# One stage for stick-breaking attention and the last SwiGLU FFN, with one weight ring

### Which function is being tuned?

```python
def swiglu(x, w_in, w_out):                      # w_in 1024 x 5632, w_out 2816 x 1024
    gate, up = jnp.split(x @ w_in, 2, axis=-1)
    return (jax.nn.silu(gate) * up) @ w_out

def stick_breaking_mixer(h, w_qkv, w_out):       # 16 heads of 64, blocks of 128 queries
...
        z = jnp.einsum("bqhd,bkhd->bhqk", qb, kb).astype(jnp.float32) * scale
        mask = k_pos[None, :] < q_pos[:, None]
        log_1m = jnp.where(mask, jax.nn.log_sigmoid(-z), 0.0)
        between = lax.cumsum(log_1m, axis=3, reverse=True) - log_1m
        att = jnp.where(mask, jnp.exp(jax.nn.log_sigmoid(z) + between), 0.0)
        outs.append(jnp.einsum("bhqk,bkhd->bqhd", att.astype(vb.dtype), vb))
...
    return o @ w_out

def macaron_layer(x, mixer, ...):
    x = x + FFN_HALF * rmsnorm(swiglu(rmsnorm(x, ffn1_pre_g), ffn1_w_in, ffn1_w_out), ffn1_post_g)
    x = x + rmsnorm(mixer(rmsnorm(x, mix_pre_g)), mix_post_g)
    x = x + FFN_HALF * rmsnorm(swiglu(rmsnorm(x, ffn2_pre_g), ffn2_w_in, ffn2_w_out), ffn2_post_g)
    return x
```

### What was edited?

The barrier between attention and the last FFN goes, and that FFN runs by quarters of 512 tokens. The side list of quarter g+1 of attention (`phase`) now holds the output projection and post-norm of quarter g, the projections of the quarter after, and then the whole FFN of quarter g: groups of three gate products, three Silu, three up products, then 24 down products. `SIDE_RATE` says how many side steps go with one unit; a step that is already due elsewhere (`while ... step()`) is forced. The FFN of the fourth quarter follows the attention. Projections, FFN and output projection share three PSUM banks and one ring of 11 weight tiles (`tiles`); the scores keep two pairs of banks. Queries go through DRAM, the attention output has one buffer, and the output is stored by quarter.

```diff
--- before.py
+++ after.py
...
+NSLOT = 11
+GATES = [(0, 1, 2), (3, 4, 5), (6, 7, 8), (9, 10, 11), (12, 13, 14), (15, 16, 17), (18, 19), (20, 21)]
+DOWN3 = [(0, 8), (8, 16), (16, 22)]
+SIDE_RATE = (1.9, 1.9, 1.3, 0.9)
+def weave(work, others, every):
+    out, others = [], list(others)
+    for n, st in enumerate(work):
+        if n % every == 0 and others:
+            out.extend(others.pop(0))
+        out.append(st)
+    for group in others:
+        out.extend(group)
+    return out
...
 def mixer1_order(k):
...
+    def norm_x(g, who, user, gain, before):
+        n, steps = norm("x", g, who, user)
+        k.HT_FREE[n] = (gain, before)
+        (k.HT_N if gain == k.GMIX[1] else k.HF_N)[g] = n
+        k.AN_USE.append(("aht", n))
+        return steps + [[("ht", n, 0)], [("ht", n, 1)]]
...
+    def ffn(g):
+        out = []
+        for js in GATES:
+            out.extend(("gate", g, j) for j in js)
+            out.extend(("silu", g, j) for j in js)
+            out.extend(("up", g, j) for j in js)
         for dc in range(8):
...
+            out.extend(("down", g, dc, part, len(users)) for part in range(3))
+        return out
...
+    def slow(groups, pause):
+        out = []
+        for group in groups:
+            out.extend(group)
+            out.extend([None] * pause)
+        return out
...
+    def phase(g):
+        out = []
+        ht_of = ("pq", (g, 7))
+        if 1 <= g <= 2:
+            out += weave(oprojs(g - 1), norm_x(g + 1, "pool", None, k.GMIX[1], ("up", (g - 2, NJ - 1)) if g == 2 else ht_of), 2)
+            user = len(users)
+            y = norm_y(g - 1, "pool", k.GMIX[1] + 1)
+            x = norm_x(g - 1, "pool", user, k.GPRE[3], ("pq", (g + 1, 7)))
+            out += weave(projections(g + 1), y + x[:3], 2)
+            out += slow(x[3:], 1)
+        elif g == 3:
+            out += oprojs(2)
+            user = len(users)
+            out += slow(norm_y(2, "pool", k.GMIX[1] + 1), 2)
+            out += slow(norm_x(2, "pool", user, k.GPRE[3], ("up", (1, NJ - 1))), 2)
+        elif g == 4:
+            out += oprojs(3)
+            user = len(users)
+            out += slow(norm_y(3, "act", k.GMIX[1] + 1), 0)
+            out += slow(norm_x(3, "act", user, k.GPRE[3], ("up", (2, NJ - 1))), 0)
+        if g >= 1:
+            out += ffn(g - 1)
+            out += slow(norm_y(g - 1, "act" if g == 4 else "pool", k.GPOST[3]), 0 if g == 4 else 2)
+        return out
...
+    start = slow(norm_x(0, "act", None, k.GMIX[1], None), 0)
+    first = projections(0)
+    out = start + first[:6]
+    side = first[6:] + slow(norm_x(1, "pool", None, k.GMIX[1], ("pq", (0, 7))), 1) + projections(1)
+    for g in range(3):
+        side += [("over", g)] + phase(g + 1)
+    side = iter(side)
+    held, over = [None], set()
     def step():
...
+        st = held[0] if held[0] is not None else next(side, ("end",))
+        held[0] = st if st is not None and (st[0] == "end" or (st[0] == "over" and st[1] not in over)) else None
+        if st is not None and st[0] == "over" and st[1] in over:
+            return step()
+        if st is not None and held[0] is None:
             out.append(st)
...
+        return held[0] is None
+    credit = 0.0
+    out.extend([("kv", 0, 0), ("kv", 0, 1), ("qk", 0), ("e", 0), ("ln", 0), ("qk", 1)])
+    for i, (g, hp, kt) in enumerate(AUNITS):
+        last = i + 1 == len(AUNITS)
+        out.extend([("tri", i), ("acc", i)])
+        if not last:
+            out.append(("e", i + 1))
+        credit += SIDE_RATE[g]
+        if credit >= 1.0:
+            credit -= 1.0
+            step()
+        out.append(("att", i))
+        if not last:
+            out.append(("ln", i + 1))
+        if i + 2 < len(AUNITS):
+            out.append(("qk", i + 2))
+        out.append(("av", i))
+        if kt == 0:
+            while g > 0 and not any(st[:3] == ("oproj", g - 1, 7) for st in out if st[0] == "oproj"):
+                step()
+            out.append(("otev", g, hp))
+            if hp == 7:
+                over.add(g)
+            g2, hp2 = (g, hp + 2) if hp < 6 else (g + 1, hp - 6)
+            if g2 < 4:
+                while ("pq", g2, hp2) not in out:
                     step()
...
+                out.append(("kv", g2, hp2))
+        while credit >= 1.0:
+            credit -= 1.0
             step()
...
+    while step():
+        pass
+    out += phase(4)
+    out = [st for st in out if st is not None]
+    n, gone = 0, None
+    fills = []
     for st in out:
...
+        key = emptied = None
+        if st[0] in ("pv", "pk", "pq", "gate", "up"):
+            key, emptied = st, ({"gate": "silu3", "up": "gated3"}.get(st[0], st[0] + "ev"), st[1:])
+        elif st[0] == "oproj":
+            key, emptied = st[:3], ("yev", (st[3], st[2]))
+        elif st[0] == "down" and st[3] == 0:
+            key, emptied = st[:3], ("yev", (st[4], st[2]))
+        elif st[0] == "astat" and st[2] == 0:
+            key, emptied = st[:2], ("arms", st[1])
+        if key is not None:
+            k.BANK[key] = (5 + len(fills) % 3, fills[-3] if len(fills) >= 3 else None)
+            fills.append(emptied)
+    k.YUSER = users
+    return tiles(k, out)
...
+def tiles(k, out):
+    at, last = 0, [None] * NSLOT
+    loads = {}
+    for pos, st in enumerate(out):
+        if st[0] == "pv" and st[3] == 0:
+            key, size, done = st[:3], 2, ("pv", (st[1], st[2], 1))
+        elif st[0] in ("pk", "pq", "gate", "up"):
+            key, size, done = st, 1, (st[0], st[1:])
+        elif st[0] == "oproj":
+            key, size, done = st[:3], 1, ("oproj", st[1:3])
+        elif st[0] == "down":
+            key, size, done = st[:4], 1, ("down", st[1:4])
+        else:
+            if st[0] == "pv":
+                for slot in range(*k.TILE[st[:3]][1:]):
+                    last[slot] = (last[slot][0], pos)
+            continue
+        if at + size > NSLOT:
+            at = 0
+        free = [last[slot] for slot in range(at, at + size) if last[slot] is not None]
+        t = len(k.TILE)
+        k.TILE[key] = (t, at, at + size)
+        loads.setdefault(max((p for _, p in free), default=-1), []).append(
+            ("ldw", key, [d for n, (d, _) in enumerate(free) if d not in [x for x, _ in free[:n]]]))
+        for slot in range(at, at + size):
+            last[slot] = (done, pos)
+        at = (at + size) % NSLOT
+    merged = loads.get(-1, [])[:]
+    for pos, st in enumerate(out):
+        merged.append(st)
+        merged.extend(loads.get(pos, []))
+    return merged
...
+        elif st[0] == "post" and k.YUSER[k.AN[st[1]][3]][2] == k.GPOST[3]:
+            _, n, d2 = st
+            _, g, _, user = k.AN[n]
+            sp.wait_ge(*k.s("aadd")((user, d2)))
+            for kc in (2 * d2, 2 * d2 + 1):
+                nc.sync.dma_start(out=k.outT[kc * 128:(kc + 1) * 128, g * 512:(g + 1) * 512],
+                                  in_=k.XT[:, kc, g * 512:(g + 1) * 512]).then_inc(*k.s("out").inc("all", 16))
...
+            for name, done in freed:
+                pool.wait_ge(*k.s("t_" + name)(done))
+            src = {"pv": lambda: k.wv_d[key[2]], "pk": lambda: k.wk_d[key[2]], "pq": lambda: k.wq_d[key[2]],
+                   "oproj": lambda: k.wo1_d[key[2]], "gate": lambda: k.wgate_d[key[2]], "up": lambda: k.wup_d[key[2]],
+                   "down": lambda: k.wdown_d[key[2]][:, DOWN3[key[3]][0] * 128:DOWN3[key[3]][1] * 128]}[key[0]]()
+            size = (DOWN3[key[3]][1] - DOWN3[key[3]][0]) * 128 if key[0] == "down" else (end - slot) * 1024
+            nc.gpsimd.dma_start(out=k.WS[:, slot * 1024:slot * 1024 + size], in_=src).then_inc(*k.s(f"ws{slot}").inc(t, 16))
...
+        elif kind == "down":
+            _, g, dc, part, user = st
+            j0, j1 = DOWN3[part]
+            w = weights(st[:4]).rearrange("p (j c) -> p j c", c=128)
+            bank = ring(st[:3]) if part == 0 else k.P8[:, k.BANK[st[:3]][0], :]
+            pe.wait_ge(*k.s("gated3")((g, j1 - 1)))
+            for j in range(j0, j1):
+                m = mm(bank, lhsT=w[:, j - j0, :], rhs=k.ACTT3[:, j, :], start=(j == 0), stop=(j == NJ - 1))
+            m.then_inc(*k.s("t_down").inc((g, dc, part)))
...
-            z = 2 * (i % 3)
+            z = 2 * (i % 2)
             pe.wait_ge(*k.s(f"kld{hp % 2}")(g * 8 + hp))
-            pe.wait_ge(*k.s("pqev")((g, hp)))
-            if i >= 3:
-                pe.wait_ge(*k.s("att")(i - 3))
+            pe.wait_ge(*k.s(f"qld{hp % 2}")(g * 8 + hp))
+            if i >= 2:
+                pe.wait_ge(*k.s("att")(i - 2))
...
+        elif kind == "silu":
+            _, g, j = st
+            i = g * NJ + j
+            act.wait_ge(*k.s("t_gate")((g, j)))
+            if i >= 3:
+                act.wait_ge(*k.s("gated3")(((i - 3) // NJ, (i - 3) % NJ)))
+            f(out=k.SG3[i % 3][:, :], in_=k.P8[:, k.BANK[("gate", g, j)][0], :],
+              func=AF.Silu).then_inc(*k.s("silu3").inc((g, j)))
...
+        elif kind == "up":
+            _, g, j = st
```

(138 more changed lines are left out.)

196 lines of the change are left out of this document (103 added, 93 removed).

### What did one profiled run look like?

How to read it: one execution, slowest core, us unless ns; L and a number is a source line. 1 busy time by engine, 2 the same in 40 slices (tenths; PEclk the granted TensorE clock), 3 DMA queues, 4 the chain that set the end, 5 groups by cost and what they waited for, 6 DMA issues and landing times.

```text
span 3880.0 us, 61602 instructions; the slowest of 8 cores (3868.2 to 3880.0 us)
## 1 busy us (share of the span) xinstructions
PE 3175.9 (82%) x22181; PEld 1476.2 (38%) x22500; DVE 1788.1 (46%) x2794; ACT 1774.9 (46%) x2243; POOL 517.7 (13%) x663
## 2 busy tenths in 40 slices
PE   6999955477776699999999967779788755499997
PEld 2444422155554244444444423334233211144443
DVE  2234265466765423433435143566666665413423
ACT  2313146566563423231322214578899999313221
POOL 0000022243442000000000100120200100000000
PEclk9999977687876899999999988989999999799998
DMA  5446450000003135444545435435222200144543
GB/s 137 78 74 126 68 109 1 9 3 3 3 3 93 29 61 86 72 76 77 79 69 82 75 50 99 92 67 107 54 57 62 53 24 12 30 70 76 110 90 84
DMA packets 109016, 247.37 MB, mean 64 GB/s; under 512 B 28208, under 2 KB 34864, under 8 KB 108720
## 3 DMA queue, kind: packets, MB, share of 16 engines
q0 software_dynamic: 58336, 180.38, 29.1%
q1 hardware_dynamic: 50384, 63.02, 5.1%
HBM read 398.55 MB, written 25.17 MB: 109 GB/s over the span
## 4 chain that ended last, share of the span: by engine, by line
PE 67%; DVE 10%; ACT 10%; issue 9%; DMA 2%; POOL 1%; DVEq 0%; SPq 0%; ACTq 0%; POOLq 0%
PE ps L270 16%; PE ps L275 16%; PE ps L290 15%; PE ps L1005 3%; ACT ATT L1115 3%; PE ps L1399 3%; ACT E L1097 2%; PE ps L1431 2%; DVE ACC L1202 2%; PE ps L996 2%; PE ps L747 1%; PE ps L1013 1%; PE ps L1050 1%; PE ps L215 1%; PE ps L1042 1%
## 5 line engine op out<-in xcount | busy, mean ns | idle before, releaser
L356 DVE TENSOR_TENSOR ACTT<-SG,ps 128x512 bf16<-128x512 f32 x352 | 241.9, 687 | 1038.9 <-PE ps L275 967.7
L317 ACT ACTIVATE SG<-ps 128x512 f32<-128x512 f32 x352 | 210.0, 597 | 1041.1 <-PE ps L270 1024.4
L270 PE MATMUL ps<-HT,WIN 128*128 128x512 bf16 x2761 | 665.1, 381 | 13.9 <-DVE HT L343 11.1
L275 PE MATMUL ps<-HT,WIN 128*128 128x512 bf16 x2759 | 663.2, 380 | 3.1
L290 PE MATMUL ps<-ACTT,WOUT 128*128 128x512 bf16 x2760 | 607.3, 379 | 2.9
L270 PEld LDWEIGHTS ps<-HT,WIN 128*128 128x128 bf16 x2816 | 276.4, 98 | 347.5 <-issue 18.8
L275 PEld LDWEIGHTS ps<-HT,WIN 128*128 128x128 bf16 x2816 | 276.6, 98 | 335.6 <-issue 6.0
L290 PEld LDWEIGHTS ps<-ACTT,WOUT 128*128 128x128 bf16 x2816 | 275.6, 98 | 332.2
L1115 ACT ACTIVATE ATT<-ps 128x1024 bf16<-128x1024 f32 (+1 forms) x288 | 277.8, 965 | 82.1 <-PE ps L1050 81.7
L1107 ACT ACTIVATE SP<-E 128x1024 bf16<-128x1024 f32 (+1 forms) x288 | 290.5, 1009 | 40.1 <-DVE ACCB L1209 0.4
L1097 ACT ACTIVATE E<-ps 128x1024 f32<-128x1024 f32 (+1 forms) x288 | 279.2, 970 | 46.7 <-PE ps L1033 46.7
(11 more groups left out here) (248 smaller groups left out, 3792.8 us busy)
## 6 DMA issues: line engine op xcount, KB each, us to landing
WIN<-l_ffn_w_in POOLq DMA_DIRECT2D x176, 512.0 KB, 6.1
WOUT<-l_ffn_w_out POOLq DMA_DIRECT2D x128, 352.0 KB, 5.3
WQ<-l_w_qk POOLq DMA_DIRECT2D x32, 512.0 KB, 5.3
XT<-xT SPq DMA_DIRECT2D x32, 256.0 KB, 9.1
xt_spill<-XT SPq DMA_DIRECT2D x32, 256.0 KB, 2.3
XT<-xt_spill SPq DMA_DIRECT2D x32, 256.0 KB, 5.3
WQ<-l_w_v POOLq DMA_DIRECT2D x16, 512.0 KB, 5.9
WOS<-l_w_out POOLq DMA_DIRECT2D x32, 256.0 KB, 3.8
```

What stands on the lines that cost most here:

```text
L270: m = mm(k.PS[i % 2][:, :], lhsT=win[:, kc, 0:128], rhs=ht[:, kc, cols], start=(kc == 0), stop=(kc == 7))
L275: m = mm(k.PS[2 + i % 2][:, :], lhsT=win[:, kc, 128:256], rhs=ht[:, kc, cols], start=(kc == 0), stop=(kc == 7))
L317: nc.scalar.activation(out=k.SG[i % 2][:, :], in_=k.PS[i % 2][:, :], func=AF.Silu).then_inc(*k.s("silu").inc(i))
L356: nc.vector.tensor_tensor(out=k.ACTT[:, jj, sb * 512:(sb + 1) * 512], in0=k.SG[i % 2][:, :], in1=k.PS[2 + i % 2][:, :], op=ALU.mult).then_ ...
```

### What were the times without the change?

| | us |
|---|---|
| time, median of 3 runs | 3907.8 |
| time, lowest and highest | 3887.14, 4107.15 |
| time of the profiled execution | 3881.01 |
| span of its slowest core (core 6) | 3880.0 |
| spans of all cores | 3868.2 to 3880.0 |
| TensorE busy (matmuls) | 3175.9 (82%) |
| VectorE busy | 1788.1 (46%) |
| ScalarE busy | 1774.9 (46%) |
| GpSimd busy | 517.7 (13%) |

### Faster or slower?

The kernel now needs 6.3% more time.

The changed kernel takes 4132.98 us at the lowest of five runs, against 3884.82 us at the lowest of four before. In some executions the cores of one die run longer at a lower granted clock, and the ratios leave these executions out. The ratio is 1.0627 (95% interval 1.0568 to 1.0685), slower by 6.3%. The forecast was 4000 us with a range of 3885 to 4110 us: the direction was right and the size was less than half of what was measured.

A forecast was written before the change was run, and what follows sets the result against it. The prediction took ScalarE to set the pace in attention and TensorE to be full in the last FFN. Its terms, -347 + 190 + 180 + 95 = +118 us on runs near 3885, gave about 4000 us, range 3885 to 4110.

The forecast's parts named there:

- FFN work: Stretch behind attention: the FFN of three quarters, 1584 matmuls at 0.22 us, leaves it, -347 us.
- bursts: First head pair of quarters 2 and 3, plus drained remainder: about 740 matmuls and norm waits, ScalarE nearly idle, +190 us.
- Silu with table loads: ScalarE in attention: about 57 lone Silu between Exp and Ln, 3.2 us each with two table loads, +180 us.
- delayed scores: Between a unit's tri and next scores: side product, two score buffers; 0.5 us for some 190 steps, +95 us.
- Who sets the pace: Attention: ScalarE sets the pace, Ln and both Exp filling 794 of 880 us; TensorE is 56% busy late in it.
- Clock left at zero: Whole kernel: clock, like DMA and VectorE (60% busy), is left at zero in the sum.
- The rival of the prediction: Attention: loads and side products share waits, second and third terms about 50 us together, some 3780 us; over 2% faster 0.13.

### Why the prediction had the direction right and the size wrong

The prediction took 347 us of FFN work away from the stretch behind attention and set 190 us of bursts, 180 us of Silu with table loads and 95 us of delayed scores against it: +118 us. Measured are some 250 us, 260 in the profiled executions.

**The main cause.** The woven FFN costs attention more than it takes off the end. The part behind attention shrank from 562 to 256 us, and attention grew from 964 to 1530 us. The 566 us fall into three parts, each the difference of two traces: 163 us when only the buffers and the order of a unit were changed and the FFN stayed outside (964 to 1128 us), 188 us for the FFN's own steps without table loads (1128 to 1315 us, with Square, whose table is always loaded, in place of Silu), and 215 us for the table loads (1315 to 1530 us). So 306 us off the end for 188 us more in attention would be a gain of 118 us, if the parts stand apart; table loads and unit structure, 378 us together, turn it into a loss of 260 us. The table loads are the largest single cost: without them the kernel was at 1.014 of the time before, with them at 1.063.

Set beside the prediction's four terms, the traces give this account:

| us | forecast | in the traces |
|---|---|---|
| FFN work gone from behind attention | -347 | -377 (562 to 185 us, where the rates leave nothing to drain) |
| two forced bursts and the drained remainder | +190 | +218 (147 in attention, 71 behind it) |
| Silu with its two loads | +180 | +252 (215, and 62 x 0.60 = 37 for the function itself, an estimate) |
| scores delayed, two pairs of banks | +95 | +163 with no FFN step in attention, and 4 left over |

The 147 us are what the first pair of heads of quarters 2 and 3 takes more with Square and the weave (126 and 117 us) than with the FFN outside (46 and 51 us). Nearly all of the 188 us are thus bursts (147) and the function itself (37): outside of the bursts the woven products cost next to nothing by themselves, at the rates of the change. The two terms that carry the miss are Silu with its loads and the delayed scores.

**Who sets the pace, and that loads would lie on its path: right, and undersized.** The prediction's 794 of 880 us for ScalarE adds up instructions that overlap; by stretch the engine was busy for 755 of these 880 us, which leaves it the engine that sets the pace. The prediction priced each of 57 woven Silu at 3.2 us, 0.60 us and two loads of 1.28 us, from the loads that the last FFN already showed. The trace has 62 of them, 3.21 us each in the timeline, with 124 loads. Taking the loads away won 215 us of attention for 159 us of loads. The other 56 us are put down to what stands behind a load: in the timeline TensorE stood 3.29 us before the next scores and its next pair of tri matmuls took 1.03 in place of 0.59 us, and without the loads the granted clock of attention rose from 0.83 to 0.92. The prediction had no term for that. Grouping the Silu of a group, 44 loads in place of 124, won 100 us and still computes the reference.

The Trainium skill, "ScalarE: Activation LUTs", section "Rules for kernel authors", says to do all functions of one table set before switching. The weave breaks that rule at every Silu, and the runs agree with it: 124 loads cost 215 us of attention. The Trainium skill, on the same page in "What ACT_TABLE_LOAD costs", puts a switch at 1283 ns of load and some 1380 ns of drain. Here the load is 1.28 us and no second part stands beside it: the load starts at 3644.79 us, 0.01 us after the Exp ahead of it ended, and the Silu starts 1.30 us later. The measurement decides.

**Bursts: counts and price near what they took.** Forced steps and remainder hold 730 matmuls by the program's order, forecast as 740. They were priced at 190 us and took 218 us. Much less can be won back: with rates that remove both the kernel is 75 us (by the ratios) to 87 us (by the lowest runs) faster, as the same products cost time where they went instead. Attention got only 21 us shorter.

**Delayed scores: the step that failed.** The prediction saw that two pairs of score banks replace three, and charged 0.5 us to each of 190 new side products, 95 us. But the cost is not one of the new side products: 163 us came with no FFN step in attention. A unit without any side step took 3.29 us in place of 3.03, with ScalarE waiting 0.41 us for the sums over later keys, since with two pairs the second Exp has to run in its own unit, or the next scores wait. And the same unit took 4.32 us where TensorE was at its 1.2 GHz level. The two pairs of banks alone, in the old kernel with its old order, made it 10% slower, attention 1355 us.

**Clock left at zero: wrong.** The granted clock of attention was 0.94 before, 0.83 after, 0.87 with the FFN apart and 0.92 with Square in place of Silu. At the lower level the chain from Ln over tri to the second Exp is longer, and with two pairs of banks nothing hides it: 4.32 against 3.29 us a unit. What brings the level down in a given stretch is not shown. The same unit, with the same wait of 1.32 us of TensorE for the second Exp, ran at both levels in one trace.

**The rival of the prediction,** that loads and side products fall into each other's waits and the kernel ends near 3780 us, is refuted: issuing the Silu of a group together won 100 us of attention for 103 us of loads fewer. Even without loads and bursts the kernel only reached 1.003 of the time before.

What stays open: the 163 us were not split by runs into the two pairs of banks, the new order of a unit and the rest of what stayed in that run (one attention-output buffer, shared ring of weights, queries through DRAM, other rates of the side steps). The trace points at the banks: up to the last unit TensorE waited 249 us, in 195 waits, for the second Exp before it formed scores, where the kernel before had 2.5 us of such waits, and 16 us for the queries from DRAM. A version with three pairs of banks and the weave was not tried; eight banks don't hold it beside three for the side products, so these would have to share one bank, as before.

### What carries over to other kernels?

Before work is moved under another stage, ask which functions it brings to the engine that sets the pace there: 62 lone Silu among Exp and Ln cost 215 us, and issuing them by threes won 100 us back with the same result. Ask next what the moved work takes away from the host stage: here smaller buffers, by the trace above all two pairs of score banks in place of three, and the order that they ask for cost 163 us before a single FFN step was woven in. Price such a loss per unit of the host stage and not per moved step, from the chain that the smaller ring closes, and once for each level of TensorE's clock.

### What did the runs show of the hardware?

Two pairs of score banks in place of three, nothing else changed, took 391 us more in attention, about 1.4 us a unit, at a mean granted clock of 0.79 against 0.94. The waits read from another run let 100 to 200 us be expected.

One and the same unit of attention, with no side work, took 3.29 us with TensorE at 2.4 GHz and 4.32 us with it at 1.2 GHz (tri pairs of 0.59 and 1.03 us), within one trace of the run with the FFN outside. The engine waited 1.32 us for the second Exp in both. That waits and slow matmuls feed each other is a reading of these figures and was not tested.
